# Ten of twelve groups of gathered rows moved from the route stage into the expert layer, behind expert 0's first three chunks

### What does this kernel compute?

```python
def expert_choice_ffn(h, router_w, w_gate, w_up, w_down):
    cap = EC_CAPACITY * n // N_EXPERTS
    aff = jax.nn.softmax((h @ router_w).astype(F32), axis=-1)
    gate, idx = lax.top_k(jnp.swapaxes(aff, 1, 2), cap)
    xe = jax.vmap(lambda hb, ib: hb[ib])(h, idx)
    a = jnp.einsum('becd,edf->becf', xe, w_gate)
    u = jnp.einsum('becd,edf->becf', xe, w_up)
    ye = jnp.einsum('becf,efd->becd', jax.nn.silu(a) * u, w_down) * gate[..., None].astype(h.dtype)
    return jax.vmap(lambda ib, yb: jnp.zeros((n, D), h.dtype).at[ib.reshape(-1)].add(yb.reshape(-1, D)))(idx, ye)
```

### What does the change do?

A class `GatheredRows` now holds the groups, the index and the gains, and both stages use it. In layer 0 the groups are taken in the order 0, 8, 1, 2, 9, 3, 4, 10, 5, 6, 11, 7 (8 to 11 are the context groups). The route stage gathers and turns the first two of this order. The other ten are issued by GpSimd in the experts stage: eight before it clears `summed` and zeroes `token_sums`, and two behind that. TensorE turns two of them behind expert 0's first chunk, four behind the second and four behind the third, through the banks of `py_l`, `py_c`, the scatter bank and `pt`; ScalarE and VectorE copy them ahead of their work for expert 0; and TensorE waits for all copies ahead of expert 1. The rows are gathered in place, into `xe_l` and `xe_c`, so ScalarE's copies of a group wait for all eight transposes of it where they waited for four. The tile `got` of nine places is gone, the first gather waits for the context index too, and layer 1 does what it did.

```diff
+class GatheredRows:
+    def __init__(self, core, groups, order, xe_l, xe_c, index, gain, streams):
+        self.core, self.groups, self.order, self.index, self.gain, self.streams = core, groups, order, index, gain, streams
+        self.xe = {"l": xe_l, "c": xe_c}
+    def landing(self, p):
+        s, g = self.groups[self.order[p]]
+        return self.xe[s].rearrange("p e k s -> p (e k s)")[:, g * D:(g + 1) * D]
+    def use(self, st, first, n, banks, landed):
+        self.first, self.banks, self.landed = first, banks, landed
+        self.turned = st.counter("route_gathered", 2 * n)
+        self.kept = [st.counter("route_kept_act", n), st.counter("route_kept_dve", n)]
+    def issue(self, p):
+        j = self.order[p]
+        self.core.nc.gpsimd.indirect_dma_start(self.landing(p), None, self.core.token_rows[:, :],
+                                               bass.IndirectOffsetOnAxis(ap=self.index[:, j:j + 1], axis=0)).then_inc(self.landed[p][0].handle, 16)
+    def turn(self, pe, p):
+        counter, n = self.landed[p]
+        i = p - self.first
+        pe.wait_ge(counter.handle, counter.at(n))
+        for half in range(2):
+            if i >= 2:
+                self.await_kept(pe, half, i - 1)
+            for k in range(4):
+                last = self.core.nc.tensor.transpose(self.banks[(2 * i + half) % 4][:, k * P:(k + 1) * P],
+                                                     self.landing(p)[:, (4 * half + k) * P:(4 * half + k + 1) * P], self.core.ident[:])
+            last.then_inc(self.turned.handle, 1)
+    def await_kept(self, eng, half, n):
+        eng.wait_ge(self.kept[half].handle, self.kept[half].at(n))
+    def piece(self, p, half, q):
+        s, g = self.groups[self.order[p]]
+        k, n, i = 4 * half + q, 2 if s == "l" else 4, 0 if s == "l" else 1
+        src = self.banks[(2 * (p - self.first) + half) % 4][:, q * P:(q + 1) * P].rearrange("p (e s) -> p e s", e=n)
+        return self.xe[s][:, n * g:n * (g + 1), k, :], src, self.gain[:, i, k:k + 1], self.streams[i][4][:, k:k + 1]
+    def keep_act(self, act, p):
+        act.wait_ge(self.turned.handle, self.turned.at(2 * (p - self.first) + 2))
+        for q in range(4):
+            dst, src, factor, offset = self.piece(p, 0, q)
+            last = self.core.nc.scalar.activation(dst, src, ACT.Identity, bias=offset, scale=factor)
+        last.then_inc(self.kept[0].handle, 1)
+    def keep_dve(self, dve, p):
+        dve.wait_ge(self.turned.handle, self.turned.at(2 * (p - self.first) + 2))
+        for q in range(4):
+            dst, src, factor, offset = self.piece(p, 1, q)
+            last = self.core.nc.vector.tensor_scalar(dst, src, factor, offset, ALU.mult, ALU.add)
+        last.then_inc(self.kept[1].handle, 1)
+ROWS_FIRST = 2
...
-        got = st.sb("got", [P, G, D]) if ctx else xe_l[:].rearrange("p (g e) k s -> p g (e k s)", e=2)
+        got = xe_l[:].rearrange("p (g e) k s -> p g (e k s)", e=2)
...
-        land = [j // 2 if ctx else min(j, 1 + j // 2) for j in range(len(groups))]
+        here = ROWS_FIRST if ctx else len(groups)
+        land = [0] * here if ctx else [min(p, 1 + p // 2) for p in range(here)]
         landed = [st.counter(f"route_landed{i}", 16 * land.count(i)) for i in range(land[-1] + 1)]
-        gathered = st.counter("route_gathered", 2 * len(groups))
-        kept = [st.counter("route_kept_act", len(groups)), st.counter("route_kept_dve", len(groups))]
+        got_rows.use(st, 0, here, bank, [(landed[i], 16 * land.count(i)) for i in land])
...
                 pool.wait_ge(tok_stored.handle, tok_stored.at(16 * tiles))
-                for j in range(len(groups)):
-                    if j == 0:
-                        pool.wait_ge(indexed.handle, indexed.at(1))
-                    if j == E // 2:
-                        pool.wait_ge(indexed.handle, indexed.at(2))
-                    if j >= G:
-                        pool.wait_ge(gathered.handle, gathered.at(2 * (j - G + 1)))
-                    nc.gpsimd.indirect_dma_start(got[:, j % G, :], None, core.token_rows[0:cols, :],
-                                                 bass.IndirectOffsetOnAxis(ap=index[:, j:j + 1], axis=0)).then_inc(landed[land[j]].handle, 16)
+                pool.wait_ge(indexed.handle, indexed.at(len(spans)))
+                for p in range(here):
+                    got_rows.issue(p)
...
-                for j in range(len(groups) if ctx else 1):
-                    gather(j)
+                for j in range(here if ctx else 1):
+                    got_rows.turn(pe, j)
                     if ctx and 4 + j < len(scatters):
                         spread_rows(4 + j)
                 if not ctx:
                     for i in range(GU_CHUNKS):
                         first_expert(i)
                         for j in ((1, 2), (3, 4), (5, 6, 7), ())[i]:
...
+            landed = [st.counter(f"route_landed{i}", 32) for i in (2, 3, 4, 5, 1)]
+            rows_late = len(got_rows.order) - 2
+            got_rows.use(st, ROWS_FIRST, rows_late + 2 - ROWS_FIRST, [py_l, py_c, banks[0], pt], [None] * ROWS_FIRST + [(counter, 32) for counter in landed for _ in range(2)])
...
+                for p in range(ROWS_FIRST, rows_late):
+                    got_rows.issue(p)
                 nc.gpsimd.memset(summed[:], 0.0).then_inc(cleared.handle, 1)
                 pool.wait_ge(cleared.handle, cleared.at(1))
                 nc.gpsimd.dma_start(core.token_sums.rearrange("(p r) n -> p (r n)", p=P), summed[:].rearrange("p t n -> p (t n)")).then_inc(zeroed.handle, 16)
                 pool.wait_ge(zeroed.handle, zeroed.at(16))
+                for p in range(rows_late, len(got_rows.order)):
+                    got_rows.issue(p)
                 for e in range(SUMMED):
...
+                        if ctx and e == 1 and i == 0:
+                            for half in range(2):
+                                got_rows.await_kept(pe, half, len(got_rows.order) - ROWS_FIRST)
                         gate_up(e, i)
+                        if ctx and e == 0:
+                            for p in ((2, 3), (4, 5, 6, 7), (8, 9, 10, 11), ())[i]:
+                                got_rows.turn(pe, p)
...
+                if ctx:
+                    for p in range(ROWS_FIRST, len(got_rows.order)):
+                        got_rows.keep_act(act, p)
...
+                if ctx:
+                    for p in range(ROWS_FIRST, len(got_rows.order)):
+                        got_rows.keep_dve(dve, p)
...
+        order = [0, 8, 1, 2, 9, 3, 4, 10, 5, 6, 11, 7] if ctx else list(range(N_EXP // 2))
```

More of the change, by code:

```diff
@@ L3080, in find @@
                     last.then_inc(found.handle, 1)
[L3082 to L3086, removed]
-                        for k in range(4):
-                            last = nc.tensor.transpose(bank[(2 * j + half) % 4][:, k * P:(k + 1) * P], got[:, j % G, (4 * half + k) * P:(4 * half + k + 1) * P], core.ident[:])
-                        last.then_inc(gathered.handle, 1)
                 def first_expert(i):
@@ L3178, in _ @@
                         for j in ((1, 2), (3, 4), (5, 6, 7), ())[i]:
-                            gather(j)
-            def keep(j, half, q):
-                s, g = groups[j]
-                src = bank[(2 * j + half) % 4][:, q * P:(q + 1) * P]
-                k, i = 4 * half + q, 0 if s == "l" else 1
-                factor, offset = gain[:, i, k:k + 1], streams[i][4][:, k:k + 1]
-                if s == "l":
-                    return xe_l[:, 2 * g:2 * g + 2, k, :], src.rearrange("p (e s) -> p e s", e=2), factor, offset
-                return xe_c[:, 4 * g:4 * g + 4, k, :], src.rearrange("p (e s) -> p e s", e=4), factor, offset
+                            got_rows.turn(pe, j)
             def place(i):
@@ L3242, in _ @@
                     keep_spread(2)
-                for j in range(len(groups)):
-                    act.wait_ge(gathered.handle, gathered.at(2 * j + (1 if ctx else 2)))
-                    for q in range(4):
-                        dst, src, factor, offset = keep(j, 0, q)
-                        last = nc.scalar.activation(dst, src, ACT.Identity, bias=offset, scale=factor)
-                    last.then_inc(kept[0].handle, 1)
+                for j in range(here):
+                    got_rows.keep_act(act, j)
                     if ctx and 4 + j < len(scatters) and j % 2 == 0:
@@ L3357, in _ @@
                     nc.vector.tensor_copy(slots_l[:], places[:])
-                for j in range(len(groups)):
-                    dve.wait_ge(gathered.handle, gathered.at(2 * j + 2))
-                    for q in range(4):
-                        dst, src, factor, offset = keep(j, 1, q)
-                        last = nc.vector.tensor_scalar(dst, src, factor, offset, ALU.mult, ALU.add)
-                    last.then_inc(kept[1].handle, 1)
+                for j in range(here):
+                    got_rows.keep_dve(dve, j)
                     if ctx and 4 + j < len(scatters) and j % 2 == 1:
```

19 lines of the change are left out of this document (10 added, 9 removed).

### Where does the old version spend its time?

One profiled execution on the slowest core, in us unless ns is written; L12 is line 12 of the kernel. 1 busy time (PEld: TensorE's weight loads), 2 busy tenths in 40 slices (PEclk: granted clock), 3 DMA queues, 4 the chain that ended last, 5 costly groups with the idle time before them and its releaser, 6 DMA issues. The chain is left out here.

```text
span 2656.3 us, 39271 instructions
## 1 busy us (share of the span) xinstructions
PE 2468.3 (93%) x16684; PEld 1535.0 (58%) x16684; DVE 1125.2 (42%) x2210; ACT 759.8 (29%) x1586; POOL 51.6 (2%) x68
## 2 busy tenths in 40 slices
PE   8989999999899999978799999997999969988887
PEld 7856888888677778765433434343767743322222
DVE  5455633333787878786200000002556542211113
ACT  4345433332532222213311111112347522111002
POOL 0000000000000000000200000000000010000000
PEclk9989999999999999988899999999999979999999
DMA  5231322222210101025899999997240469999996
GB/s 204 106 144 67 132 89 99 95 101 101 78 50 33 50 32 50 32 111 206 329 384 385 383 390 382 389 382 297 101 159 2 191 253 363 428 428 428 428 428 280
DMA packets 58101, 570.46 MB, mean 215 GB/s; under 512 B 6815, under 2 KB 15015, under 8 KB 24776
## 3 DMA queue, kind: packets, MB, share of 16 engines
q1 hardware_dynamic: 50904, 544.37, 51.3%
q0 software_dynamic: 5584, 18.35, 2.2%
q10 hardware_dynamic: 1440, 5.24, 0.5%
HBM read 554.84 MB, written 13.11 MB: 214 GB/s over the span
## 5 line engine op out<-in xcount | busy, mean ns | idle before, releaser
L2922 PE MATMUL moe_gate<-ring,moe_xe_l 128*32 128x512 f32 (+1 forms) x1240 | 192.0, 598 | 18.0 <-DMA ring<-in_moe_gu 12.2
L3906 DVE SCALAR_TENSOR_TENSOR moe_hidden<-moe_hidden,moe_gate_rows,moe_up 128x512 f32<-128x512 f32 x31 | 23.2, 748 | 400.1 <-ACT moe_hidden L3829 400.1
L2922 PE MATMUL moe_up<-ring,moe_xe_l 128*32 128x512 f32 (+1 forms) x1240 | 189.9, 594 | 0.0
L3934 DVE SCALAR_TENSOR_TENSOR residual<-experts_psc,mod,residual 128x512 f32<-128x512 f32 (+1 forms) x78 | 54.8, 708 | 305.9 <-PE experts_psc L3770 169.8
L3690 PE MATMUL experts_py_l<-ring,experts_turn_l 128*32 128x512 f32 (+1 forms) x1136 | 142.0, 596 | 3.8 <-DMA ring<-in_moe_down 3.1
L1019 DVE TENSOR_TENSOR mlp_w_lo<-ring,mlp_w_hi 128x512 fp32r<-128x512 f32 x144 | 96.7, 689 | 97.7 <-ACT mlp_w_hi L964 97.4
L3829 ACT ACTIVATE moe_hidden<-moe_gate 128x512 f32<-128x512 f32 x31 | 18.5, 597 | 361.3 <-PE moe_up L2922 361.3
L964 ACT CAST mlp_w_hi<-ring 128x512 fp32r<-128x512 f32 x144 | 86.4, 618 | 123.3 <-PE mlp_acc L920 123.3
L2922 PEld LDWEIGHTS moe_up<-ring,moe_xe_l 128*32 128x32 f32 (+1 forms) x1240 | 49.5, 115 | 107.7 <-issue 107.7
L2922 PEld LDWEIGHTS moe_gate<-ring,moe_xe_l 128*32 128x32 f32 (+1 forms) x1240 | 44.6, 115 | 100.7 <-issue 69.5
L918 PE MATMUL mlp_acc<-mlp_h_hi,mlp_w_hi 128*128 128x512 f32 x256 | 100.0, 391 | 0.0
(11 more groups left out here) (658 smaller groups left out, 5099.7 us busy)
## 6 DMA issues: line engine op xcount, KB each, us to landing
ring<-in_moe_gu SPq DMA_DIRECT2D x91, 2048.0 KB, 11.1
ring<-in_moe_down SPq DMA_DIRECT2D x45, 2048.0 KB, 10.0
ring<-in_ada_w SPq DMA_DIRECT2D x24, 2048.0 KB, 7.8
ahead_wide_early<-in_moe_gu SPq DMA_DIRECT2D x9, 2048.0 KB, 30.5
ahead_wide_high<-in_moe_gu SPq DMA_DIRECT2D x9, 2048.0 KB, 30.5
ahead_wide_low<-in_moe_gu SPq DMA_DIRECT2D x9, 2048.0 KB, 30.4
normed<-in_moe_gu SPq DMA_DIRECT2D x9, 2048.0 KB, 30.5
ring<-in_w_up SPq DMA_DIRECT2D x8, 2048.0 KB, 7.8
```

The source lines that it names most:

```text
L2922: last = core.nc.tensor.matmul(banks[m][at:at + n, :], xe_l[:, e, k, a:a + n], columns(2 * kk + m, FH * half, FH), start=(k == 0), stop=(k ...
```

### How fast was the old version?

| | us |
|---|---|
| median of 3 runs | 2656.2 |
| lowest, highest | 2655.74, 2662.9 |
| the profiled execution, its own time | 2658.91 |
| its span, first to last instruction | 2656.3 |
| mean granted TensorE clock | 0.972 |
| TensorE busy | 2468.3 (93% of the span) |
| VectorE, ScalarE, GpSimd busy | 1125.2, 759.8, 51.6 |
| data moved | 570.46 MB, mean 215 GB/s |

### What happened to the run time?

The kernel now needs 0.53% more time.

The changed kernel takes 2673.9 us (median of seven runs, 2671.3 to 2675.7) against 2656.7 (seven runs, 2653.9 to 2666.3) for the kernel before on the same chip: a ratio of 1.0053, interval 1.0041 to 1.0065. That is slower by half a per cent, as forecast, and by more than forecast. The ratio is smaller than that of the two medians (1.0065), because the kernel before spreads over 12 us; the means, 2673.5 and 2659.3, are 14.2 apart. Against the 2656.2 from which I reckoned, the ratio gives 2670: inside the range of 2655 to 2672, but beyond the +13 at which the forecast's own ends stopped. The median of 2673.9 lies 2 us above the range. The profiled execution took 2672.5 us with a span of 2670.6, 14.3 more than the span before.

The account below looks back on a forecast made before the run. TensorE was taken to bound the layer. The sum -14.0 + 1.0 + 12.4 + 10.4 + 0.8 - 0.8 = +9.8 us on the 2656.2 median gave 2666 us, range 2655 to 2672.

Parts of the forecast that it names:

- the forecast's own ends: Bounds of the main forecast: +5 us if chunk 4 stays behind the zeroing, +13 if the ring also slows gather six.
- The last pair: Gathers eleven and twelve, behind the zeroing: TensorE waits 10.4 us between chunks 2 and 3 of expert 0.
- in time: Rival at the pair behind the zeroing: TensorE waits only 1.7 us and keeps its clock; 2655 us, chance 0.19.
- faster: Rival ahead of group 0: the first wait shrinks too, because only two gathers are queued; 2647 us, chance 0.03.
- Worse: Rival: every pair is late and GpSimd's eighth issue stalls; 2674 us, chance 0.08.
- the stage begin: Part 1: the experts' first matmul, called T0, comes at 1281.6 and not 1295.62; -14.0 us.
- chunk 0: Expert 0's first chunk at T0: half clock for 2 us costs +1.0 us, between 0 and 2.6.
- pair one and chunk 1: Behind chunk 0 in expert 0: pair turned without a wait by T0 + 8.1, chunk 1 done by T0 + 13.3.
- when the last pair lands: Part 3: zeroing's landing, two issues and 4.4 us give T0 + 34.9; chunk 5's traffic makes it T0 + 36.1.
- GpSimd's chain: Ahead of the last pair: eight issues, memset, zeroing DMA, its landing at T0 + 28.9, two more issues, 4.4 to land.
- part 2: Ten groups' transposes moved behind expert 0's chunks: 11.0 us added, or 12.4 with the last pair at half clock.

Follow-up runs that it names:

- e1: Changed kernel with all ten experts-stage gathers issued ahead of the zeroing: ratio 1.0015 against the kernel before.
- e2: Changed kernel with the last two gathers issued right behind the zeroing without awaiting it: one execution, no ratio; silu 69.2 us after the first gather's issue.
- e7: Changed kernel with 64 unused transposes ahead of the first gathered ones: ratio 1.0046 against the kernel before.
- e3: Changed kernel with all twelve gathers issued in the route stage, ten groups still turned behind expert 0's chunks: ratio 1.0024 against the kernel before.
- e11: e10 with 26 unused transposes ahead of the first group: ratio 1.0017 against the kernel before.
- e10: e9 with the third chunk's load also held until the first two gathers have landed: ratio 1.0018 against the kernel before.
- e12: e11 with the fourth chunk's load waiting for only six of the ten gathers: ratio 1.0023 against the kernel before.
- e6: e1 with no more than four gathers in flight: ratio 1.0026 against the kernel before.
- e9: e6 with the fourth chunk's load held until all ten gathers have landed: one execution, no ratio; silu 62.8 us after the first gather's issue.
- e4: e3 with the load of expert 0's third chunk held until the first two gathers have landed: ratio 1.0031 against the kernel before.

### Why was the prediction right in its mechanism and short in its size?

**Held.** The last pair, behind the zeroing in GpSimd's queue, is where time is lost: 10.22 us measured, 10.4 predicted; that the two are so near is luck, as shown below. Its gathers were issued 30.2 us after T0 (predicted: some 30), the pair ran at the half clock (3.6, predicted 3.3), four groups in a row took 5.2 (5.3), chunk 3 took 5.8 (6.0), and behind expert 0 nothing grew. e1 shows the cause: with that pair ahead of the zeroing the ratio falls from 1.0053 to 1.0015. The rivals "in time" and "faster" fell with the 10.22. "Worse" fell too: no other pair was awaited, and GpSimd's eight issues ran at 1.25 us each, without a stall.

**Missed: the stage begin, -12.4 in place of -14.0** (T0 from 1295.62 to 1283.19). 0.8 is a later first issue and 0.4 a later landing. The rest is group 1: I took 1.4 us from 24 transposes of which the first part ran at half clock and the rest at full, and group 1 stands in the half-clock part: it took 1.91.

**Missed: chunk 0, +2.9 in place of +1.0.** It took 8.1 us. I saw that TensorE rests at the stage's step, but put the half clock at 2 us of the chunk with no row behind the 2. It rested 1.85 us, and the clock came back at 1289, 5.8 us after T0. The term went beyond its own end of 2.6, which was too low: 5.2 us at half speed do only half of a chunk.

**Missed: pair one and chunk 1, +1.0.** They took 8.1 us where I had 7.1 (1291.33 to 1299.47). It is the mild form of the standstill, of which I had no row.

**Missed, and the step that counts: when the last pair lands, T0 + 38.9 in place of T0 + 36.1.** I had the zeroing's 2 MB go through alone in 5 us, as in rows 9. The landing was near what I had (15.5 us after its issue, predicted 15.0), but not on that way. The queues of the kernel after from 1301.3 to 1311.2 (packets, MB, share):

```profile
q1 hardware_dynamic: 147, 2.15, 50.7%
q0 software_dynamic: 135, 2.08, 49.4%
```

Ring and zeroing shared evenly, and each moved its 2 MB in some 10 us. The last pair then took 7.5 us from its second issue (1314.64 to 1322.13), where I had 5.6: from 1313.4 to 1318 the ring's queue moved 1.85 MB and the rows' queue 0.06. The other 1.0 us is the later issue (T0 + 30.2, predicted 29.2). TensorE also arrived later, at T0 + 28.7 (25.7), by the terms above. So two errors of about 3 us left their difference, the wait, right.

By the bundles of the Trainium skill (DMA: Bandwidth & Descriptors, Queues, rings and completion order), two gathers issued together could have passed in one turn and landed up to 3 us earlier than by my sum. Here the trace doesn't agree: they landed 1.9 us later than by my sum, counted from the second issue. But equal numbers of packets in such a stretch, which I took as evidence against bundles, can't tell bundles from turns of one packet: both give them.

Likewise I charged the wait to GpSimd's chain (landing, completion, two issues, 4.4 to land). e2 takes the first half of that chain away and the wait stays at 10.8: the bound is the data in front of the pair, 2 MB of zeroing and the ring's chunks.

The sum as measured: -12.4 + 2.9 + 1.0 + 12.7 (transposes: 1.9 + 5.2 + 2.0 + 3.6) + 10.2 + 0.1 (chunk 2) + 0.6 (chunk 3) - 0.8 = **+14.3**, with silu 14.2 later. Against the +9.8 predicted, 4.5 more. Term by term that is 1.6 of the begin, 1.9 of chunk 0 and 1.0 of chunk 1. But the wait ends with the landing: had chunks 0 and 1 taken what I gave them, TensorE would, by this reckoning, only have waited the longer (no run shows it alone; in e7 chunk 0 took 5.4 us, and the pair was still ready at T0 + 39.1). Along the path that ended last it is 1.6 of the begin and 2.8 of the landing; the rest cancels. The forecast's ends moved the ring's chunks by a few us and kept the begin and the zeroing's 5 us alone on the engines, which is why they stopped at +13.

**What the change could have brought.** Its gain is a begin 13.3 us earlier. From T0 to silu it needs 36.2 us even with no wait for rows (e3), where the kernel before needs 21.7. Of the 14.5 more, 12.3 are the transposes, put into a layer in which TensorE is 99% busy, and 2.7 the half clock in chunk 0; 0.6 went the other way, as chunk 3 was no longer awaited. My part 2 had 11.0 for the transposes at full clock: with no wait between them the four groups behind chunk 2 go in a row too and take 5.2 us and not 3.8. Before, they ran while rows arrived; that was cover, not loss. Only with the hold and the clock of e11 is there something to win, by an estimate: its 57.0 less its wait of 6.3 is 50.7, against 54.9. That version would need all rows, two chunks and the zeroing in time, and e10 to e12 didn't get them there.

**Open.** What makes the standstill isn't settled. It appears where eight or more gathers are issued in a row at the begin of the layer (after, e1, e2, e7), not with four in flight (e6, e9 to e12), nor with twelve issued in the route stage or eight in layer 1. Zeroing in the route stage, or not at all, wasn't tried.

### What carries over to other kernels?

Work moved from a wait into a full stage costs its whole duration there, so the gain to expect is the begin that comes earlier less all moved work: here 13.3 less 12.3, and the half clock behind the earlier begin (2.7) turned that into a loss before the first collision. When a wait ends with a landing, what TensorE does ahead of it only changes how long it waits: size the landing first. A transfer that a full stage needs soon must not be issued behind a large one that nobody awaits; and not awaiting that one (e2) changes nothing, as long as it stands in front. Before holding one stream back for another, add up the bytes due in the stretch: here rows, two chunks and the zeroing did not fit before TensorE asked, and each rearrangement (e6, e9 to e12) only chose which of them was late.

### What did the runs show of the hardware that I had not expected?

- A stage did not end before GpSimd's gathers had landed: last issue at 1284.67, landed after 7.1 us, next stage at 1292.3 (e3), and 1284.32, 7.7 us and 1292.6 (e4), though no engine's own program waited for them.
- A run of ten gathers issued at the begin of a stage went with a copy 6.3 us behind its transposes, a load issued 8 us after its slot was free, and TensorE pausing 1.0 and 1.5 us with no wait (e1). With eight in a row it was 5.2 us and a pause of 1.0 (e7), with at most four in flight 1.1 us (e6).
- After a long wait the granted clock came back at different distances. Before, it was back 5.0 us after TensorE's restart with transposes all through the earlier trace rows, and behind the last pair's wait by 1326.5, 4.4 us after it. With a rest of 1.85 us in between, it was back 11.8 us after the restart (1277.23 to 1289), so that chunk 0 ran at 1.2 GHz for almost 6 us.
